# Issuing the score products of a chunked gated linear attention alternately for two heads on different halves of the partitions

## The edit

The four groups of a level are issued as two pairs. A pair has the same two chunks and the two halves of the partitions, in a bank each, and its products alternate between the halves. The groups come in the order 0, 2, 1, 3, in the list of products and in the merges.

```diff
+SCORE_ORDER = (0, 2, 1, 3)
...
-        out += [(f"scA{l}{g}", "intra_done", 4 * l + g + 1) for g in range(4)]
+        out += [(f"scA{l}{g}", "intra_done", 4 * l + k + 1) for k, g in enumerate(SCORE_ORDER)]
...
-                for g in range(4):
-                    p0, tp = 64 * (g // 2), g % 2
-                    b = begin(f"scA{l}{g}")
+                for tp in range(2):
+
+                    pair = [begin(f"scA{l}{2 * hh + tp}") for hh in range(2)]
                     for ii in range(2):
                         for f in range(2):
                             t = tile_cols(2 * tp + ii)
-                            ins = mm(b[:, tile_cols(2 * ii + f)], ksrc[p0:p0 + 64, f, t], qsrc[p0:p0 + 64, f, t],
-                                     start=True, stop=True)
-                    end(ins)
+                            for hh, b in enumerate(pair):
+                                r_ = slice(64 * hh, 64 * hh + 64)
+                                ins = mm(b[:, tile_cols(2 * ii + f)], ksrc[r_, f, t], qsrc[r_, f, t], start=True, stop=True)
+                                if ii and f:
+                                    end(ins)
...
-                for g in range(4):
+                for k, g in enumerate(SCORE_ORDER):
                     b = done(dve, f"scA{l}{g}")
                     if l:
-                        dve.wait_ge(sem("intra_done"), 4 * (l - 1) + g + 1)
+                        dve.wait_ge(sem("intra_done"), 4 * (l - 1) + k + 1)
```

## What the kernel has to compute

```python
def _gla(q, k, v, log_a):
    # q, k, log_a (B,S,4,64); v (B,S,4,128)
    ...
    def step(state, inp):
        qb, kb, vb, ab = inp
        cum = jnp.cumsum(ab, axis=1)
        inter = jnp.einsum('blhk,bhkv->blhv', qb * jnp.exp(cum), state)
        rel = jnp.exp(jnp.where(causal, cum[:, :, None] - cum[:, None, :], -jnp.inf))
        scores = jnp.einsum('bthk,btshk,bshk->btsh', qb, rel, kb)
        intra = jnp.einsum('btsh,bshv->bthv', scores, vb)
        ...
        return state, inter + intra
```

## Baseline

| what | value |
|---|---|
| median time of three runs | 1516.01 us |
| the profiled execution, its own time | 1524.25 us |
| its span | 1522.5 us |
| TensorE matmul (PE) busy | 1355.1 us, 89% |
| VectorE (DVE) busy | 1053.9 us, 69% |
| ScalarE (ACT) busy | 782.5 us, 51% |
| share of the chain that ended last | PE 54%, DVE 16%, DMA 15% |
| score products, line 935 | 256 matmul instructions, 34.4 us busy, from 127.5 to 192 us |
| level merges, line 1778 on DVE | 21.9 us busy, 22.1 us idle before them, 21.4 of it until PE line 935 |
| granted TensorE clock, share of full (2.4 GHz) | 0.61 from 127.5 to 135 us, 0.50 from 135 to 145, 0.59 from 145 to 155, 1.00 from 155 to 195 |
| PE busy from 120 to 127.5 us | 3.32 of 7.5 us |

### Profiler output for the unedited kernel

The page is one execution under the profiler, slowest core; times in us unless marked ns, Lnnn a source line. Parts: engine busy times, 40 slices in busy tenths (PEclk is TensorE's granted clock), DMA queues, the critical chain, the costliest instruction groups (busy, mean ns, idle before and its releaser), DMA issues.

```text
span 1522.5 us, 19383 instructions
## 1 busy us (share of the span) xinstructions
PE 1355.1 (89%) x6386; PEld 1037.3 (68%) x6386; DVE 1053.9 (69%) x1292; ACT 782.5 (51%) x957; POOL 437.5 (29%) x323
## 2 busy tenths in 40 slices
PE   3798988987799889999878699999999999999984
PEld 1586868644465446887874587878877888887851
DVE  0438477267399772644448598888888999998828
ACT  3712143242233444222131388888888888888821
POOL 1100010001221100000000166566666666665610
PEclk9896989978899999999999799999999999999998
DMA  9224112200311614223232599999999999999856
GB/s 299 69 84 139 57 55 83 69 1 14 104 56 65 227 55 166 83 95 121 96 125 83 202 367 382 382 387 381 366 354 379 356 352 360 354 366 360 321 212 238
DMA packets 126585, 314.57 MB, mean 207 GB/s; under 512 B 24197, under 2 KB 61386, under 8 KB 118090
## 3 DMA queue, kind: packets, MB, share of 16 engines
q1 hardware_dynamic: 108250, 288.73, 52.9%
q0 software_dynamic: 18288, 25.21, 4.6%
HBM read 316.49 MB, written 38.80 MB: 233 GB/s over the span
## 4 chain that ended last, share of the span: by engine, by line
PE 54%; DVE 16%; DMA 15%; ACT 6%; issue 5%; SPq 2%; POOL 1%; POOLq 0%; DVEq 0%; ACTq 0%
PE bank L867 13%; PE bank L1231 8%; PE bank L872 7%; DMA ring<-in_exp_w_up 6%; PE bank L1259 6%; DMA arena<-h_dram,tok_of 5%; PE bank L1235 4%; PE bank L1218 2%; PE bank L935 2%; DVE arena L1956 2%; DVE top L1955 2%; DMA ring<-in_w_in 2%; PE bank L1164 1%; ACT arena_parts L1587 1%; PE bank L1108 1%
## 5 line engine op out<-in xcount | busy, mean ns | idle before, releaser
L2200 DVE TENSOR_TENSOR ring_parts<-ring,arena_parts 128x2048 fp32r<-128x2048 f32 x186 | 424.0, 2290 | 64.8 <-ACT arena_parts L1587 57.4
L1587 ACT ACTIVATE arena_parts<-ring 128x2048 fp32r<-128x2048 f32 x186 | 356.4, 1927 | 65.5 <-DMA ring<-in_exp_w_up 59.7
L1231 PE MATMUL bank<-arena_parts,oTA_parts 128*128 128x512 f32 x496 | 199.9, 403 | 3.9 <-DVE oTC_parts L2215 1.5
L1231 PE MATMUL bank<-arena_parts,oTC_parts 128*128 128x512 f32 x496 | 194.6, 392 | 0.0
L1259 PE MATMUL bank<-arena_parts,oTB_parts 128*128 128x512 f32 x496 | 160.3, 404 | 5.9 <-DVE ring_parts L2200 5.9
L867 PE MATMUL bank<-hT_parts,ring_parts 128*128 128x512 f32 x344 | 148.9, 433 | 6.6 <-ACT arena L1510 3.7
L780 POOL DMA_INDIRECT y_dram<-arena,row_of x62 | 102.3, 1649 | 178.0 <-ACT arena L1614 173.3
L867 PE MATMUL bank<-x_parts,ring_parts 128*128 128x512 f32 x344 | 141.3, 411 | 0.0
L754 POOL DMA_INDIRECT arena<-h_dram,tok_of x63 | 120.5, 1912 | 56.2 <-POOL tok_of L766 52.7
L1235 PE MATMUL bank<-ring_parts,oTA_parts 128*128 128x512 f32 x496 | 134.2, 393 | 0.0
L1342 ACT ACTIVATE ring_parts<-ring 128x2048 fp32r<-128x2048 f32 (+1 forms) x38 | 64.7, 1706 | 109.1 <-DMA ring<-in_w_in 62.4
(11 more groups left out here) (414 smaller groups left out, 2284.8 us busy)
## 6 DMA issues: line engine op xcount, KB each, us to landing
ring<-in_exp_w_gate SPq DMA_DIRECT2D x124, 512.0 KB
ring<-in_exp_w_up SPq DMA_DIRECT2D x124, 512.0 KB
ring<-in_exp_w_down SPq DMA_DIRECT2D x62, 1024.0 KB
ring<-in_w_in SPq DMA_DIRECT2D x25, 1024.0 KB, 5.4
ring<-in_ada_w SPq DMA_DIRECT2D x16, 1024.0 KB, 5.8
arena<-y_dram SPq DMA_DIRECT2D x8, 1536.0 KB, 9.8
arena<-in_ada_w SPq DMA_DIRECT2D x4, 2048.0 KB, 13.3
x<-in_x SPq DMA_DIRECT2D x2, 2048.0 KB, 9.3
```

The costliest lines, as they stand in the source:

```text
L1231: mm(out_gu, t[c][:, tile_cols(4 * k + j)], hi[:, :, j, :], start=(k == 0 and j == 0 and x_ == 0), stop=False)
L1587: A(w_hi[c][k], w_raw[c][k], ACT.Copy).then_inc(sem("gu_hi_ready" if k < 2 else "down_hi_ready"), 1)
L2200: v.tensor_tensor(w_lo[c][k], w_raw[c][k], w_hi[c][k].bitcast(F32), ALU.subtract).then_inc(sem("gu_lo_ready" if k < 2 else "down_lo_ready" ...
```

## On the chip

New time over old: 0.9958, so close to no change.

Nine runs of each kernel on one chip gave a median of 1511.27 us after the change (1507.21 to 1518.08) against 1518.07 us before (1515.44 to 1519.49). The ratio is 0.9958, with a 95% interval from 0.9944 to 0.9972: the change saves 6.4 us, between 4.2 and 8.5. A second set of six runs on another occasion gave 0.9949 (0.9930 to 0.9968), 7.8 us.

What follows compares the result with a forecast made beforehand. TensorE's pace was taken to set the stage from 127 to 189 us. Levels 0 and 1 give 3.3 us, level 2 gives 3, levels 3 to 6 give 6.4: 12.7, taken as 12, so 1504 us, 8 in 10 between 1498 and 1510.5.

Steps and rivals of the forecast that it cites:

- The mechanism: Score products on TensorE: two array halves work at once and their loads overlap, 55 to 60 ns an instruction, not 107.
- Levels 3 to 6: Score products of these levels on TensorE: about 1.6 us saved in each, 6.4 us together.
- Levels 0 to 2: First score levels on TensorE: levels 0 and 1 keep some 3.3 us of 5, level 2 gives 3 of 6.44 us.
- That nearly all reaches the end: After the score stage: nearly all of 12.7 us reaches the end, as what follows starts earlier as a whole; 12 taken.
- The way to the other side: TensorE's clock stays at 1.2 GHz up to 190 us, costing some 25 us, ending at 1529 us; chance of slower 0.06.

## Looking back

### Why the prediction was right in direction and wrong in size

The stage in question is that of the score products, from the start of level 0 (near 127 us) to the end of the last conditioning product (near 189 us before). The forecast was 1504 us, 12 us less, between 1498 and 1510.5; measured were 1511.27 us, with a ratio that is worth 6.4 us. About 2 us of the distance are the base: the forecast counted from 1516.0 us, the median of three runs, and nine runs put it at 1518.1. The rest is the gain, half of what was forecast.

**The main cause of the 6.4 us.** Two heads' score products on different halves of the partitions run at once in TensorE, and a level's 32 instructions take 1.99 us in place of 3.43 at the full clock. In levels 3 to 6, which follow each other on TensorE with only gate projections between them, all of that reaches the end: with only levels 3 to 7 alternating, the timed kernel gained 5.5 us (ratio 0.9964, 0.9943 to 0.9984), and 4 x 1.44 is 5.8. With the products alternating between two banks of the same half, a level kept its 3.43 us and nothing was gained (1.0013, 0.9994 to 1.0032).

**The mechanism held.** The forecast read from the queries' products of branch B, which already alternate between halves (237 ns for one of 512 columns), that loads and products of different halves overlap, and expected 55 to 60 ns for an instruction in place of 107. It is 62 ns (1.99 us by 32). The Trainium skill, "TensorE: Matmul & The Clock Gate", Part 3 on packing small matmuls, states that matmuls in distinct row groups run at the same time; the traces here agree, with a factor of 1.72 for two groups of 64 rows, 128 columns and float32.

**Levels 3 to 6: right.** Forecast 6.4 us; 5.8 in the traces, 5.5 timed alone. Their VectorE work had the room that was expected of it.

**Levels 0 to 2: the step that failed.** The forecast put them at 3.3 us for levels 0 and 1 and 3.0 us for level 2, half its 12 us, from durations of one profile in which TensorE ran at half its clock for 24 us just there. Timed alone, these levels gave 3.3 us (ratio 0.9978, 0.9964 to 0.9993), where 6.3 was counted. Three things were missed. First, VectorE stands close behind: the operands of level 2 come out of its queue at 138.2 us, behind a merge and a split of weights, in the trace of before as well:

```profile
132.28 2.56 DVE L1778 COPY_PREDICATED arena<-oTC,bank 128x512 f32<-128x512 int32 x4
134.74 2.26 DVE L1685 TENSOR_TENSOR ring_parts<-ring,ring_parts 128x2048 fp32r<-128x2048 f32 x1
...
137.53 0.68 DVE L1768 TENSOR_TENSOR arena<-arena 128x512 f32<-128x512 f32 x1
```

While TensorE's levels 0 and 1 and the conditioning product last until 141.5 us, at the half clock, they hide that; at the full clock they end at 136 us and VectorE decides. With spare products in TensorE's gaps, so that levels 0 and 1 ran at the full clock, level 2 started at 137.85 us with serial products and 138.01 us with alternating ones: the saving of the first two levels was gone. Secondly, level 2 was priced at 3 us from its 6.44 us at the half clock; after the change it took 3.1 us at the full clock, where a serial level takes 3.43, since its second pair waited 0.8 us for the merge that frees a bank. Thirdly, those 24 us at the half clock are no property of the kernel. The same instructions took 61.2 us in this stage in three profiles, and 57.5 and 56.4 us when it was moved in time by spare products ahead of it; and with levels 0 to 2 untouched and only the later ones changed, the clock was back at full 11 us sooner. What levels 0 to 2 give hangs on the clock in the profiles: 6.6 us with a long stretch at the half clock against a short one; some 2 us with spare products in the gaps, where levels 0 and 1 ran at the full clock and level 2 at the half; and, as an estimate for the full clock throughout, 0.3 us (3.43 less 3.1). The 3.3 us of the timed runs lie between these. How much of the half clock a usual timed execution has in this stage isn't shown, so the cause of just 3.3 us stays open.

**That nearly all reaches the end: true of the profiles.** Branch A's first product with ones, right behind the stage, came 13.5 us earlier in the second profile, and the spans differ by 13.6. The forecast of that pair would have been right, and partly by luck, since 2.4 us of it lie in a gate projection that the change doesn't touch and that ran at another clock. The profiled executions of three serial kernels (before twice, 1524.25 and 1523.44 us, and with banks alternating in one half, 1524.26 us) lie above their timed medians (1518 to 1522), those of the change (1510.68 and 1511.34) lie at or just below theirs (1511.27 and 1512.59).

**The way to the other side did not come.** The forecast feared that TensorE, with gaps between its shorter levels, would stay at 1.2 GHz up to 190 us. The clock was back at full at 137 and 135 us in the two profiles of after, earlier than in this stage of any kernel with serial levels 0 to 2 (142 to 153 us), though TensorE was busy for 22.6 of 30 us from 120 to 150 us where it had been busy for 25.8.

**What stays open.** No trace shows the timed executions one by one. That most of those of the kernel before spend less time at the half clock in this stage than its profiled ones is argued: with the gaps filled, the kernel before was 3.8 us shorter in this stage in its profile and no faster timed (ratio 1.0004), and the stage moved in time was shorter too. It isn't shown, and the granted clock averaged over a whole execution doesn't bear it out: it was 0.943 in the mean of 29 timed executions of the kernel before (0.937 to 0.949) and 0.945 and 0.943 in the two profiled ones, though such a mean can't tell this stage from the others. Nor is it shown why the clock comes back sooner in one execution than in another. And the two parts of the change timed alone give 5.5 and 3.3 us, the whole 6.4 and 7.8; the intervals are too wide to say whether they add up.

### What to carry to other kernels

Where products use 64 of the 128 partitions, issue them alternately for the two halves into two banks: a run of them took 1.99 us in place of 3.43 here, and all of it counted where TensorE set the pace. Before pricing a saving, look at the granted clock of the stretch it lies in: durations at the half clock nearly double the saving (here a level went from 6.44 to some 3.8 us at the half clock, and from 3.43 to 1.99 at the full one) and hide the engine that stands next in line, so work the stage out at the full clock too, with the next engine's queue laid beside it, and forecast between the two. A pair takes two banks at once: see which product has to be read before the second of them is free. One profiled execution can lie several microseconds from the median of the timed ones; hold its own time against theirs before taking a difference of two profiles for the gain.

### What the runs showed of the hardware

- The same instructions at nearly the same moment met half-clock stretches of different length: about 24 us in three profiles (back at full at 153 us), 14 us in a fourth (142 us), and 17 us where four spare products stood ahead of the stage.
- The clock fell after TensorE had been busy only 6.6 of the 13 us from 115 to 128 us. With spare products in these gaps (11.0 of 13 us busy) it stayed at 1.00 there, and fell at 138 us instead, after a wait of 1.85 us ahead of level 2 (serial products).
- Two halves of 64 rows gave a factor of 1.72 on float32 products of 128 columns (62 ns against 107 an instruction); with 512 columns, 237 ns for alternating halves stand against 450 ns for a product of all 128 rows.
